# Down weights of 32 experts: from SyncE's DMA queue to ScalarE's

## The chip, the cores and the metric

One core of a Trainium2 chip runs the whole program in one launch. The metric is the device time in microseconds (us), the median of three runs; the profile is of one execution more.

## What the kernel must compute

One layer of a hybrid encoder for 384 tokens (256 of a prompt, 8 x 16 of running streams; 16 meta tokens besides): an input projection, a gated short convolution and a state-space mixer, an output projection with a residual add, and then a mixture of experts, which is all that the change touches:

```
pc = softmax(t @ w_coarse)                 # 4 groups, the best one is taken
wk = softmax(top2 of t @ w_fine in that group) * pg
hg = t @ w_gate[e];  hu = t @ w_up[e]      # 32 experts: (2048, 256) each
act = silu(hg) * hu * gate
out = act @ w_down[e]                      # (256, 2048)
```

Every expert's gate, up and down weights are float32, 2 MB each, so 6 MB an expert and 192 MB in all. Each token goes to two experts, 24 tokens to an expert on average.

## The kernel before

The program is written engine by engine: each engine has its own list of instructions, in order, and counting semaphores between them. The first 935 us or so hold the layer up to the router. Then comes the expert loop, e = 0 to 31, some 17 us each.

Weights of one expert come as six loads of 1 MB into six buffers, mraw[0] to mraw[5]: gate and up for the first half of the 2048 input features (0, 1), gate and up for the second half (2, 3), and the two halves of the down weights (4, 5). Each buffer exists once, so the load for the next expert can go out only when the current contents have been read. All six are issued by SyncE in a fixed order (lines 513 to 543): `load_g` waits until VectorE has finished with the buffer (`mlo`), `load_d` waits for TensorE's down products of the former expert, the first half on `dn_half`, the second on `dn_done`. In the steady loop the order is gate/up 0 and 1 of expert e+1, down 0 and 1 of expert e-1, gate/up 2 and 3 of expert e+1. A wait in this list holds up everything behind it.

Gate and up weights are split into a rounded part and a rest: ScalarE copies the raw buffer into mHg (`mhi_`, line 811), VectorE subtracts and writes mLg (`mlo_`, line 1820). TensorE multiplies both (`gate_up`, line 1209). Down weights are read by TensorE straight from the buffer (`down`, line 1229), eight products per half.

TensorE's order for expert e (`body`, line 1233): transpose the activations of e-1, gate_up(e) in two halves, transpose the tokens of e+1, down(e-1). ScalarE's order (`body`, line 857): copy the finished output of e-2 out of PSUM (`y_out`, tile yo, line 830), the transposed activations of e-1 (`ah`, tile aT, line 824), weight copies 0 and 1 of e+1, the sums of e (`low_part`, tile gu, line 836), tokens of e+1 (`xh`), silu of e, weight copies 2 and 3 of e+1. GpSimd gathers an expert's tokens and scatters its outputs by indirect DMA. ScalarE's DMA queue is used for small loads and for the four stores of vbuf (line 786) that precede the loop.

After the loop the last outputs are scattered, gathered again per token, added, normalised and stored.

Of the kernel before, what the change touches and what calls it, by code (L numbers as in the profile page):

```python
# [48 lines left out]
def build(nc, ins, outs):  # L49
# [15 lines left out]
    NE = w_gate.shape[1]  # L65
# [17 lines left out]
    with ctx:  # L83
# [3 lines left out]
        def sem(name):  # L87
            return ctx.enter_context(nc.semaphore(name))
# [116 lines left out]
        mraw = [mraw_a[:, x, :] for x in range(2)] + [mraw_b[:, x, :] for x in range(4)]  # L205
# [127 lines left out]
        m_in = [sem(f"m_in{s}") for s in range(MRAW)]  # L333
        mhi, mlo = sem("mhi"), sem("mlo")
        gu_half, gu_full, dn_done = sem("gu_half"), sem("gu_full"), sem("dn_done")
# [3 lines left out]
        dn_half = sem("dn_half")  # L339
# [15 lines left out]
        def ge(eng, s, v):  # L355

            if not (isinstance(v, int) and v <= 0):
                eng.wait_ge(s, v)
# [68 lines left out]
        XT += [(P, x_prompt[0][i * P:(i + 1) * P, :], L + i * P) for i in range(x_prompt.shape[1] // P)]  # L427
        XT += [(NB * L, x_sample.rearrange("b j d -> (b j) d"), NPC * L)]
        XR = [(src, c0) for _, src, c0 in XT[1:]]
        assert len(XT) == QX and NB * L == P and x_prompt.shape[1] % P == 0  # L430
        assert [c0 for _, c0 in XR] == [L + q * TQ for q in range(Q)]

        w_in_v = w_in[0].rearrange("(k p) n -> p k n", p=P)
# [6 lines left out]
        w_down_v = w_down[0].rearrange("e (k p) n -> e p k n", p=P)  # L440
# [17 lines left out]
        def _(sp):  # L458
# [10 lines left out]
            for i, (n, src, _) in enumerate(XT):  # L469
                sp.dma_start(xt[0:n, i, :], src).then_inc(x_in[i], 16)  # L470
# [42 lines left out]
            def load_g(e, i):  # L513

                src = (w_up_v if i % 2 else w_gate_v)[e][i // 2]
                ge(sp, mlo, 4 * (e - 1) + i + 1)
                sp.dma_start(mraw[i].rearrange("p (i m) -> p i m", i=2), src).then_inc(m_in[i], 16)

            def load_d(e, k):
                ge(sp, dn_done if k else dn_half, e)  # L520
                sp.dma_start(mraw[4 + k], w_down_v[e][:, k, :]).then_inc(m_in[4 + k], 16)

            sp.wait_ge(ml_done, 4)
# [5 lines left out]
            for k in range(2):  # L529
                load_d(0, k)  # L530
# [1 line left out]
                for i in range(4):  # L532
                    load_g(e, i)
            with sp.Fori(2, NE - 1) as e:
                for i in range(2):
                    load_g(e + 1, i)
                for k in range(2):
                    load_d(e - 1, k)
                for i in range(2, 4):
                    load_g(e + 1, i)  # L540
            for e in range(NE - 2, NE):
                for k in range(2):
                    load_d(e, k)

            sp.wait_ge(mlo, 4 * NE)
            sp.wait_ge(dn_done, NE)
# [36 lines left out]
        def _(act):  # L583
# [220 lines left out]
            def mhi_(e, i):  # L804

                act.wait_ge(m_in[i], e * 16 + 16)
                if i < 2:
                    ge(act, gu_half, e)
                else:
                    ge(act, gu_full, e)  # L810
                act.activation(mHg[:, i, :], mraw[i], ACT.Copy).then_inc(mhi, 1)  # L811

            def xh(e):

                for b in range(2):
                    act.wait_ge(xg_tr, e * 2 + b + 1)
                    act.activation(xT[:, UK * b:UK * (b + 1), 0:C],
                                   PS[:, 2 + b, :].rearrange("p (k c) -> p k c", k=UK)[:, :, 0:C],
                                   ACT.Copy).then_inc(xh_done, 1)

            def ah(e):
                act.wait_ge(a_tr, e + 1)
                ge(act, dn_done, e)
                act.activation(aT[:, :, 0:C], PS[:, 1, 0:2 * CM].rearrange("p (k c) -> p k c", k=2)[:, :, 0:C],  # L824
                               ACT.Copy).then_inc(ah_done, 1)

            def y_out(e):
                act.wait_ge(dn_done, e + 1)
                ge(act, yo_out, e * 16)
                act.activation(yo[0:C, :].rearrange("p (n c) -> p n c", n=4), PS[0:C, 4:8, :],  # L830
                               ACT.Copy).then_inc(yo_done, 1)

            def low_part(e):
                act.wait_ge(gu_full, e + 1)
                ge(act, am_done, e)
                act.activation(gu[0:C, :], PS[XL:XL + C, 0, 0:2 * DE], ACT.Copy).then_inc(cp_done, 1)

            def slot_scales(e):
                act.activation(scl[0:C, :], sct[0:C, e, :], ACT.Copy).then_inc(scl_done, 1)

            def silu(e):
                act.wait_ge(gs_done, e + 1)
                act.wait_ge(scl_done, e + 1)
                act.activation(sg[0:C, :], gu[0:C, 0:DE], ACT.Silu, scale=scl[0:C, 0:1]).then_inc(silu_done, 1)
# [11 lines left out]

            def body(e, first, second, last):
                if not (first or second):
                    y_out(e - 2)
                if not first:  # L860
                    ah(e - 1)
                if not last:
                    for i in range(2):
                        mhi_(e + 1, i)
                low_part(e)
                if first:
                    act.wait_ge(sct_done, 1)
                slot_scales(e)
                if not last:
                    xh(e + 1)  # L870
                silu(e)
                if not last:
                    for i in range(2, 4):
                        mhi_(e + 1, i)

            body(0, True, False, False)
            body(1, False, True, False)
            act.wait_ge(v_out, 16 * NOB)
            with act.Fori(2, NE - 1) as e:
                body(e, False, False, False)  # L880
            body(NE - 1, False, False, True)
            y_out(NE - 2)
            ah(NE - 1)
            y_out(NE - 1)


# [38 lines left out]
        def _(pe):  # L925
# [24 lines left out]
            def x_columns(k):  # L950

                if k == 0:
                    pe.wait_ge(xn_done, QX)
                if k == 2:
                    pe.wait_ge(ptr_read, 1)
                if k == UK:
                    pe.wait_ge(xn_done, QX + 2)
                ge(pe, ul_done, k - 3)
                for i, (n, _, c0) in enumerate(XT):
                    ins = pe.transpose(PS[:, B_X + k % 4, c0:c0 + n], xt[0:n, i, k * P:(k + 1) * P],  # L960
                                       ident[0:n, 0:n])
                ins.then_inc(xtr, 1)
# [1132 lines left out]
```

## Time and profile before

| | |
|---|---|
| median of 3 runs | 1583.95 us (1583.47 to 1584.68) |
| the profiled execution | 1584.01 us, its span 1582.1 us |
| TensorE busy | 1470.3 us (93%) |
| VectorE / ScalarE / GpSimd busy | 951.2 / 679.3 / 424.4 us |
| SyncE's DMA queue (q1) | 321.80 MB, 58.4% of 16 engines |
| GpSimd's DMA queue (q0) | 15.96 MB, 2.7% |
| ScalarE's DMA queue (q10) | 4.99 MB, 1.0% |
| chain that ended last | TensorE 54%, DMA 26%, VectorE 13% |

The page cuts the span into 40 slices of some 40 us. In its DMA line, tenths of the mean busy share of the 16 DMA engines, the slices before the expert loop show 3 to 4, and those of the loop 9, which stands for 90% or more; in its GB/s line they show 100 to 150 and 363 to 385. Busy shares of the whole span are thus averages over two stages with different limits, and the stage that the change touches must be read by itself.

### The profile page before, as it was taken

How to read it: one execution, taken by the hardware profiler on the slowest of the kernel's cores; microseconds unless marked ns; L12 is line 12 of the kernel's file. 1: busy time of each engine (PE TensorE's matmuls, PEld its weight loads, DVE VectorE, ACT ScalarE, POOL GpSimd, SP SyncE). 2: the span in 40 equal slices, each digit the busy share in tenths (PEclk: the TensorE clock that was granted, in tenths of full speed). 3: DMA queues.
4: the chain of work that ended last, by engine and by line, in shares of the span. 5: the costliest groups of instructions: out<-in, count | busy, mean ns of one | idle time of the engine just before them, and what ended most of it. 6: DMA issues, size and time to landing. Idle time of an engine off the chain costs nothing.

```text
span 1582.1 us, 20135 instructions
## 1 busy us (share of the span) xinstructions
PE 1470.3 (93%) x7310; PEld 1155.8 (73%) x7310; DVE 951.2 (60%) x1231; ACT 679.3 (43%) x660; POOL 424.4 (27%) x560
## 2 busy tenths in 40 slices
PE   5999999999999999999999976999999898999993
PEld 4999899989999999999978864545544454454541
DVE  7779768899486343333444437665666666566524
ACT  6323322332322232222322254766666666666631
POOL 1399999939910000000000002111111111111100
PEclk9999999999999999999999986999999999999996
DMA  8334333333434346334344436999999999999955
GB/s 227 102 103 133 107 103 111 109 106 110 131 109 131 124 124 221 119 120 133 126 140 153 175 150 224 363 382 385 378 371 384 380 368 367 372 369 378 367 190 239
DMA packets 167231, 343.50 MB, mean 217 GB/s; under 512 B 25442, under 2 KB 112674, under 8 KB 155256
## 3 DMA queue, kind: packets, MB, share of 16 engines
q1 hardware_dynamic: 154672, 321.80, 58.4%
q0 software_dynamic: 5632, 15.96, 2.7%
q10 hardware_dynamic: 6872, 4.99, 1.0%
q8 instruction: 37, 0.61, 0.2%
q14 instruction: 18, 0.15, 0.0%
HBM read 336.89 MB, written 20.50 MB: 226 GB/s over the span
## 4 chain that ended last, share of the span: by engine, by line
PE 54%; DMA 26%; DVE 13%; ACT 5%; issue 2%; SPq 0%; POOL 0%; DVEq 0%; ACTq 0%; POOLq 0%
PE PS L1001 37%; DMA mraw_b<-w_up 23%; PE PS L1121 8%; DVE mLg L1820 4%; ACT mHg L811 4%; DVE spL L1317 2%; PE PS L1229 2%; PE PS L1209 1%; PE PS L981 1%; PE PS L1018 1%; DMA vbuf<-xt 1%; PE PS L960 1%; DMA xt<-x_sample 1%; PE PS L1030 1%; DVE tmp L1655 0%
## 5 line engine op out<-in xcount | busy, mean ns | idle before, releaser
L1001 PE MATMUL PS<-uHL,spH 128*128 128x384 f32 (+1 forms) x1984 | 517.4, 342 | 1.7 <-ACT tmp L735 1.0
L1317 DVE TENSOR_TENSOR spL<-raw,spH 128x2048 fp32r<-128x2048 f32 x100 | 236.9, 2369 | 270.9 <-ACT spH L601 269.6
L1001 PEld LDWEIGHTS PS<-uHL,spH 128*128 128x128 f32 x1984 | 360.1, 188 | 16.6 <-issue 14.5
L601 ACT ACTIVATE spH<-raw 128x2048 fp32r<-128x2048 f32 x100 | 191.4, 1914 | 392.8 <-PE PS L1001 297.5
L1001 PE MATMUL PS<-uHL,spL 128*128 128x384 f32 (+1 forms) x992 | 336.8, 340 | 0.0
L1209 PE MATMUL PS<-mHg,xT 128*128 128x512 f32 x512 | 212.8, 416 | 38.3 <-DVE mLg L1820 38.2
L1229 PE MATMUL PS<-mraw_b,aT 128*68 128x512 f32 x512 | 226.6, 596 | 2.0 <-ACT aT L824 2.0
L1820 DVE TENSOR_TENSOR mLg<-mraw_b,mHg 128x2048 fp32r<-128x2048 f32 x64 | 146.3, 2291 | 136.5 <-ACT mHg L811 136.5
L1209 PE MATMUL PS<-mLg,xT 128*64 128x512 f32 x512 | 207.4, 405 | 0.0
L1001 PEld LDWEIGHTS PS<-uHL,spL 128*128 128x128 f32 x992 | 187.3, 189 | 0.0
L1820 DVE TENSOR_TENSOR mLg<-mraw_a,mHg 128x2048 fp32r<-128x2048 f32 x64 | 143.9, 2288 | 62.2 <-ACT mHg L811 61.7
L1209 PEld LDWEIGHTS PS<-mHg,xT 128*128 128x128 f32 x512 | 100.4, 196 | 96.2 <-DVE mLg L1820 49.4
L811 ACT ACTIVATE mHg<-mraw_b 128x2048 fp32r<-128x2048 f32 x64 | 121.9, 1910 | 112.5 <-DMA mraw_b<-w_gate 63.0
L1229 PEld LDWEIGHTS PS<-mraw_b,aT 128*68 128x68 f32 x512 | 69.1, 140 | 133.9 <-issue 129.2
L1001 PE MATMUL PS<-tHL,spH 128*128 128x384 f32 x512 | 130.3, 335 | 0.3 <-DVE spL L1317 0.3
L811 ACT ACTIVATE mHg<-mraw_a 128x2048 fp32r<-128x2048 f32 x64 | 118.9, 1906 | 24.0 <-PE PS L1209 23.5
L2013 POOL DMA_INDIRECT ybuf<-yo,ids x32 | 30.4, 950 | 308.7 <-ACT yo L830 298.0
L1121 PE MATMUL PS<-spH,mHL 128*128 128x512 f32 x384 | 98.8, 393 | 1.1 <-DVE spL L1317 1.1
L1001 PEld LDWEIGHTS PS<-tHL,spH 128*128 128x128 f32 x512 | 92.5, 188 | 1.1 <-issue 1.1
L1209 PEld LDWEIGHTS PS<-mLg,xT 128*64 128x64 f32 x512 | 71.6, 140 | 21.1
L1001 PE MATMUL PS<-tHL,spL 128*128 128x384 f32 x256 | 85.7, 335 | 0.0
L1121 PEld LDWEIGHTS PS<-spH,mHL 128*128 128x128 f32 x384 | 71.2, 188 | 15.9 <-issue 1.5
(329 smaller groups left out, 1655.8 us busy)
## 6 DMA issues: line engine op xcount, KB each, us to landing
raw<-w_in SPq DMA_DIRECT2D x64, 1024.0 KB, 5.8
mraw_b<-w_down SPq DMA_DIRECT2D x64, 1024.0 KB, 11.9
mraw_a<-w_gate SPq DMA_DIRECT2D x32, 1024.0 KB, 12.2
mraw_a<-w_up SPq DMA_DIRECT2D x32, 1024.0 KB, 12.7
mraw_b<-w_gate SPq DMA_DIRECT2D x32, 1024.0 KB, 13.3
mraw_b<-w_up SPq DMA_DIRECT2D x32, 1024.0 KB, 13.4
raw<-w_o SPq DMA_DIRECT2D x16, 1024.0 KB, 5.0
raw<-w_conv_out SPq DMA_DIRECT2D x8, 1024.0 KB, 5.5
```

Of the source, the lines that this page charges most:

```text
L601: act.activation(spH[:, s, :], raw[:, s, :], ACT.Copy).then_inc(hi_done, 1)
L811: act.activation(mHg[:, i, :], mraw[i], ACT.Copy).then_inc(mhi, 1)
L960: ins = pe.transpose(PS[:, B_X + k % 4, c0:c0 + n], xt[0:n, i, k * P:(k + 1) * P], ident[0:n, 0:n])
L981: ins = pe.matmul(PS[:, m, 0:T], PT[w][:, n, c + m * P:c + (m + 1) * P], uHL[:, a, k, :], start=k == 0 and (w, a) == (0, 0), stop=k == KD ...
L1001: ins = pe.matmul(PS[:, b + m, 0:rhs.shape[3]], PT[w][:, s, k * UW + m * P:k * UW + (m + 1) * P], rhs[:, a, k0 + k, :], start=first and k ...
L1018: pe.matmul(PS[:, b, 0:T], BT[32 * s:32 * s + 32, ft, c, :], xs[32 * s:32 * s + 32, ft, :], start=True, stop=True).then_inc(bu_done, 1)
L1121: ins = pe.matmul(PS[:, b + q, :], mHL[:, a, 4 * kk + k, q * P:(q + 1) * P], PT[w][:, w_s, k * OW:(k + 1) * OW], start=kk == 0 and k == 0 ...
L1209: ins = pe.matmul(PS[0:m, 0, 0:2 * DE], xT[:, half * UK + k, 0:m], MG[w][:, 2 * half:2 * half + 2, k * DE:(k + 1) * DE], start=half == 0 a ...
L1229: ins = pe.matmul(PS[0:CM, 4 + c, :], aT[:, k, :], mraw[4 + k][:, c * 512:(c + 1) * 512], start=k == 0, stop=k == 1)
L1317: dve.tensor_tensor(spL[:, s, :], raw[:, s, :], spH[:, s, :].bitcast(F32), ALU.subtract).then_inc(lo_done, 1)
L1820: TT(mLg[:, i, :], mraw[i], mHg[:, i, :].bitcast(F32), ALU.subtract).then_inc(mlo, 1)
L2013: pool.indirect_dma_start(out=ybuf[:, :], out_offset=bass.IndirectOffsetOnAxis(ap=ids[0:C, 0:1], axis=0), in_=yo[0:C, :], in_offset=None, ...
```

## The change

`load_d` leaves SyncE's list from expert 1 on (expert 0 stays, without a wait). ScalarE gets a `load_d` of its own, which waits until all down products of the former expert are done, and then issues both halves. It stands at the head of ScalarE's body(e) for expert e-1, ahead of `y_out`, and once more behind the loop for the last expert. SyncE's list in the loop is then the four gate and up loads of e+1.

```diff
             def load_d(e, k):
-                ge(sp, dn_done if k else dn_half, e)
                 sp.dma_start(mraw[4 + k], w_down_v[e][:, k, :]).then_inc(m_in[4 + k], 16)
...
             with sp.Fori(2, NE - 1) as e:
-                for i in range(2):
+                for i in range(4):
                     load_g(e + 1, i)
-                for k in range(2):
-                    load_d(e - 1, k)
-                for i in range(2, 4):
-                    load_g(e + 1, i)
-            for e in range(NE - 2, NE):
-                for k in range(2):
-                    load_d(e, k)
...
+            def load_d(e):
+                act.wait_ge(dn_done, e)
+                for k in range(2):
+                    act.dma_start(mraw[4 + k], w_down_v[e][:, k, :]).then_inc(m_in[4 + k], 16)
+
...
             def body(e, first, second, last):
                 if not (first or second):
+                    load_d(e - 1)
                     y_out(e - 2)
...
             body(NE - 1, False, False, True)
+            load_d(NE - 1)
             y_out(NE - 2)
             ah(NE - 1)
             y_out(NE - 1)
```

## Rows read from the trace of the kernel before

**Rows 1.** Stretches of 50 us: busy us per engine, clock, DMA share, GB/s.
```profile
core 0: us, PE busy (x) PEld busy (x) DVE busy (x) ACT busy (x) POOL busy (x), PEclk, DMA share, GB/s
...
1200.00:1250.00 50.00, 46.09 (x180) 24.12 (x179) 30.65 (x24) 33.00 (x30) 6.99 (x12) 1.00 1.01 376
```

**Rows 2.** DMA of 1000 to 1500 us: all packets; issues, KB, us to landing.
```profile
DMA packets 43144, 188.11 MB, mean 376 GB/s; under 512 B 5848, under 2 KB 5848, under 8 KB 34520
...
mraw_b<-w_down SPq DMA_DIRECT2D x56, 1024.0 KB, 12.0
```

**Rows 3.** The chain of waits in order of time: start, us, what.
```profile
1029.30 1.92 ACT mHg L811
...
1211.56 13.38 DMA mraw_b<-w_up
...
1511.94 1.93 ACT mHg L811
```

**Rows 4.** Waits (total us, times, longest): SyncE 1000 to 1540, TensorE to 1500.
```profile
SPq L521 <- PE PS L1229: 183.4, 60, 11.0
...
PE PS L1209 <- DVE mLg L1820: 38.2, 21, 3.9
...
PEld PS L1229 <- DMA mraw_b<-w_down: 0.3, 1, 0.3
```

**Rows 5.** Timeline of one expert: start, us, engine, line, what, idle time before.
```profile
1203.24 3.77 SPq L521 DMA_DIRECT2D mraw_b<-w_down  x2
...
1207.29 1.92 ACT L811 ACTIVATE mHg<-mraw_b 128x2048 fp32r<-128x2048 f32 x1 [1.88 <-DMA mraw_b<-w_up]
...
1209.11 1.85 ACT L830 ACTIVATE yo<-PS 52x2048 f32<-52x2048 f32 x1
...
1215.58 0.59 ACT L836 ACTIVATE gu<-PS 52x512 f32<-52x512 f32 x1 [0.86 <-PE PS L1209]
...
1216.89 7.08 PE L1229 MATMUL PS<-mraw_b,aT 128*68 128x512 f32 x16
```

**Rows 6.** Timeline of ScalarE in one of the first experts.
```profile
1001.78 3.72 ACT L811 ACTIVATE mHg<-mraw_a 128x2048 fp32r<-128x2048 f32 x2 [1.82 <-PE PS L1209]
```

**Rows 7.** Timeline: two of the four vbuf stores in ScalarE's queue.
```profile
879.07 0.38 ACTq L786 DMA_DIRECT2D vbuf<-xt  x1
...
938.11 0.37 ACTq L786 DMA_DIRECT2D vbuf<-xt  x1
```

**Rows 8.** DMA queues (packets, MB, share) of 879 to 880, 941 to 942, 942 to 948.
```profile
q10 hardware_dynamic: 4, 0.01, 2.0%
...
q10 hardware_dynamic: 10, 0.02, 5.2%
...
q1 hardware_dynamic: 255, 1.90, 79.0%
q10 hardware_dynamic: 252, 0.52, 22.1%
```

**Rows 9.** Stretches of 4 us, columns as in rows 1.
```profile
1464.00:1468.00 4.00, 4.00 (x24) 2.75 (x22) 3.23 (x2) 3.08 (x4) 0.87 (x2) 1.00 0.89 363
...
1216.00:1220.00 4.00, 4.00 (x19) 1.77 (x18) 3.41 (x5) 1.81 (x5) 1.18 (x2) 1.00 0.96 384
```

**Rows 10.** Timeline of the loop's end, SyncE's queue and ScalarE.
```profile
1523.66 3.76 SPq L521 DMA_DIRECT2D mraw_b<-w_down  x2
...
1527.10 1.87 ACT L830 ACTIVATE yo<-PS 52x2048 f32<-52x2048 f32 x1 [5.02 <-PE PS L1229]
1528.87 0.24 ACT L824 ACTIVATE aT<-PS 128x104 f32<-128x104 f32 x1
```

**Rows 11.** Line 521, the issues of 1523.66 and 1527.1 alone: landing times.
```profile
DMA to landing us min/median/max: 4.6/4.6/4.6
...
DMA to landing us min/median/max: 4.7/4.7/4.7
```

**Rows 12.** The chain of waits, the last expert's down products.
```profile
1529.16 7.10 PE PS L1229 x16
```

## The prediction

> **What bounds the kernel now.** I read the table of stretches first. In the expert loop (about 1000 to 1500 us) the 16 DMA engines are busy for the whole of a 50 us stretch (share 1.01), while TensorE works 46.1 of the 50, VectorE 30.7 and ScalarE 33.0 [rows 1]. Over all 500 us the queues move 188.11 MB, 376 GB/s, and a down half takes 12.0 us from issue to landing [rows 2], against 4.6 us when nothing stands ahead of it [rows 11]: it stands in line behind other loads. So the loop is bound by transfers.
>
> The chain of waits says the same. From expert to expert it is: the last up half lands, ScalarE copies it, VectorE subtracts, SyncE issues the next one, and that is under way for 13.38 us [rows 3]. The copies that begin this link stand at 1029.30 and 1511.94 with 27 experts between them [rows 3]: 17.88 us each. TensorE alone could go faster; it waits for split weights in 21 of some 27 experts, 38.2 us, 1.4 us an expert on average [rows 4].
>
> SyncE's queue waits 183.4 us for down products (line 521) [rows 4]. That looks like the stall that the change takes away, but it is a wait of an issuer while the engines are full, and by itself it costs nothing.
>
> **The change part by part.**
>
> Bytes: six loads of 1 MB per expert before and after, gathers and scatters the same. With the engines full the period stays 17.88 us, unless they run dry or the weights come late. So the loop itself is 0, and I look for what moves around it.
>
> *Gate and up loads in SyncE's queue.* They no longer wait for the former down products. What that can give back at most is the time in which the engines are not full. Of the 125 stretches of 4 us from 1000 to 1500, 19 have a share of 0.96 or less, from 0.89 to 0.96 [rows 9], some 0.06 on average missing: 19 x 4 x 0.06 = about 5 us. Not all of it stems from this wait, and where it does, the queue holds other loads. I take 0, and -5 as the end.
>
> *Down loads move to ScalarE.* Let T be the end of the fourth weight copy of body(e), 1207.29 + 1.91 = 1209.20 [rows 5]. Before, SyncE issued the first half at 1203.24, as soon as the first half of the former down products was done, and the second 3.4 us later [rows 5]. Now both are issued after T, since ScalarE gets to them only there, and after all eight former products. The first half goes out 6 us later, the second 2.6 us later. The added wait itself stops nobody: the yo copy that follows waits for the same semaphore, and at 1209.11 it starts with no idle time [rows 5].
>
> *The issue on ScalarE.* One takes 0.38 us there [rows 7], two 0.8; the loop's address arithmetic has no row for this engine, so I allow 1.2. Behind it are queued the yo copy, the aT copy, the first two weight copies of the next expert and the copy into gu, on which TensorE's next but one step hangs. The gu copy waits 0.86 us for TensorE [rows 5], and in the first experts, where TensorE sets the pace, the weight copies wait 1.82 us [rows 6]. That covers about all of it; without this cover it would be at most 0.3 us per expert, 8 us. I take 0.
>
> *Do the down weights still come in time?* TensorE starts with the first half at 1216.89 and needs the second half of 7.08 us later, at 1220.4 [rows 5]: T+7.7 and T+11.2. Two rows bound the start of a ScalarE transfer. Alone, the vbuf store issued at 879.07 has its first packets before 880: 0.9 us [rows 7, 8]. Behind four SyncE loads, the one of 938.11 shows its first ten packets in 941 to 942: some 3.6 us [rows 7, 8]. Once both queues run, packets alternate: 255 of SyncE's queue and 252 of ScalarE's in the same 6 us, though one kind has 7.4 KB and the other 2 KB on average [rows 8]. A down row is 8 KB, a gate or up run 4 KB, so a down load gets two thirds of the 405 GB/s of that stretch ((1.90 + 0.52) MB in 6 us), 270 GB/s: 3.9 us per half. For the finish I take what 4.6 us alone leaves beyond 0.9 us of start and 2.6 us at 405 GB/s: 1.1 us. With 0.2 us to the first issue the halves land at T+6.1 and T+10.0 at best, T+8.8 and T+12.7 at worst. The second half is thus between 1.2 us early and 1.5 us late. At T there are two or three loads ahead in SyncE's queue, not four, so I take a start of 2.6 us: T+11.7, 0.5 us late. In the 21 experts where TensorE waits for split weights anyway this is swallowed; in the other 6 it isn't: 6 x 0.45 = 2.7 us (bounds 0 and 6 x 1.5 = 9).
>
> The Trainium skill (DMA: Bandwidth & Descriptors, Specifications) gives a first byte after about 0.6 us for transfers issued from SyncE or ScalarE. By that figure the second half would be early, this term 0 and the sum 2.7 us. The trace differs: 0.9 us alone and 3.6 us behind a full queue, so I go by the rows.
>
> *The end of the loop.* This one has no cover. The last expert's first down half was issued at 1523.66, in the middle of the down products before it, and landed 4.6 us later, at 1528.3; its products began at 1529.16, just after the yo and aT copies of 1527.10 and 1528.87 [rows 10 to 12]. Now it goes out after all products, at 1527.2, and lands, at the 4.7 us that the second half took [rows 11], at 1531.9. The second half follows 2.6 us of transfer later, 1534.5, before it is needed (1531.9 + 3.55). ScalarE's copies, later by 1.2 us, would be done at 1530.3, so the load decides: 1531.9 - 1529.16 = +2.7 us, all of it on the path to the end, since scatter, second gather and final norm follow. Bounds: +1.2 (only the issues count) and +3.5 (a start some 0.8 us later).
>
> Sum: 2.7 + 2.7 = +5.4 us against the profiled execution's 1584.01 us (span 1582.1 us): 1589.4 us. The median of the runs is 1583.95 us, so 1589.3.
>
> **The rivals.**
>
> *Down weights late everywhere (slower still).* Should the two queues share by bytes instead of packets, a half takes 1.049 MB / 0.203 = 5.2 us, and with the late start the second lands at T+0.2+3.6+10.4+1.1 = T+15.3. With 3.5 us of products after it the slots come free at T+18.8, past the 17.88 us: a loop of its own, 0.9 us longer, over some 25 experts +23 us, with the end 1610. It decides from a landing at T+14.4 on. For it: the 3.6 us, and the store of 938.11 had to wait until SyncE's first loads were through. Against it: the equal count of packets.
>
> *The freed queue fills the gaps (not slower).* SyncE's gate and up loads go out up to 2 us earlier where down products finish late, the 5 us of missing share come back, and down weights are never late: -5 + 2.7 = -2.3, 1581.7 us; with the end hidden too, 1579. It decides when the gaps [rows 9] stem from this queue. For it: 60 waits of line 521 [rows 4]. Against it: the share is 1.01 on average [rows 1], and ScalarE's later issue leaves fewer loads in line.
>
> *Two queues move more.* With both busy the engines moved 405 GB/s, in the loop 376 [rows 2, 8]. Were the loop to reach 405, 483 us would shrink by 7%, 34 us: about 1555. Against it: that stretch has no gathers or scatters, and share 1.01 says the engines are full.
>
> The Trainium skill speaks against this rival (DMA: Bandwidth & Descriptors, Rules for kernel authors): issuing from several engines brings no bandwidth, as all use the same 16 DMA engines. The packet counts, where one queue gave way to the other, agree [rows 8].
>
> **How the numbers follow.** Forecast (late at the end, now and then in the loop): 0.56, own range 1584 to 1597. Late everywhere: 0.14. Gaps filled: 0.22. More moved: 0.08. A measurement tells 0.2%, 3.2 us, from no change. Of the forecast's 0.56, 0.45 lie above 1587.2 and 0.11 within; of the gaps' 0.22, 0.09 lie below 1580.8 and 0.13 within. Slower 0.45 + 0.14 = 0.59, same 0.24, faster 0.09 + 0.08 = 0.17. The range takes in the forecast's bounds, most of the gaps and the nearer part of late everywhere: 1579 to 1604.
>
> **What would show it.** Right: share and GB/s of 1000 to 1500 as before, and the chain's period near 17.9 us; down loads (ScalarE's queue) issued within 1 us after the fourth weight copy, landing in 8 to 12 us; a few waits of line 1229 for w_down, where before there was one of 0.3 us [rows 4]; TensorE's waits for mLg smaller by as much; 2.7 us between the yo copy's end and the last expert's down products. Wrong: a period below 17.5 us, a share clearly lower, waits for w_down in nearly every expert (late everywhere), or an end of the loop that is no longer than before.

## The result: 0.5% slower

| | time (us) | ratio to before, 95% interval |
|---|---|---|
| before | 1583.95 (1580.7 to 1584.68) | |
| changed | 1592.35 (1590.09 to 1594.75) | 1.0054 [1.004, 1.0068] |
| changed, once more beside other kernels | 1591.24 (1589.87 to 1592.66), before 1583.98 | 1.0043 [1.003, 1.0056] |

Forecast were 1589.3 us and a range of 1579 to 1604: the sign and the place were right, the loss of 8.4 us (7.3 the second time) was larger than the 5.4 us of the sum. The profiled execution took 1594.75 us, the longest of the five; its span is 1592.8.

**The loop.** The stretch that answers to [rows 1], columns as there, and the DMA of 1000 to 1500 us that answers to [rows 2]:

```profile
1200.00:1250.00 50.00, 47.59 (x194) 24.99 (x192) 32.25 (x24) 32.80 (x32) 6.42 (x11) 1.00 0.97 368
```

```profile
DMA packets 42896, 186.70 MB, mean 373 GB/s; under 512 B 5816, under 2 KB 5816, under 8 KB 34400
...
q1 hardware_dynamic: 30367, 117.09, 61.1%
q10 hardware_dynamic: 8064, 58.72, 29.9%
...
mraw_b<-w_down ACTq DMA_DIRECT2D x54, 1024.0 KB, 10.0
```

The same 500 us as one stretch, before and changed:

```profile
1000.00:1500.00 500.00, 461.82 (x1856) 248.09 (x1855) 310.51 (x224) 324.34 (x308) 71.61 (x113) 0.99 1.00 376
1000.00:1500.00 500.00, 460.18 (x1840) 241.92 (x1839) 310.48 (x225) 326.37 (x308) 76.05 (x112) 0.99 0.97 373
```

The down loads are now in q10, a third of the bytes, and land in 10.0 us instead of 12.0 (11.6 in the second profile of the changed kernel). Yet the engines move 373 GB/s in place of 376, and their share is 0.97 where it was 1.00. Of the chain that answers to [rows 3], two links (start, us, what):

```profile
1031.92 1.92 ACT mHg L803
...
1482.40 1.92 ACT mHg L803
```

And from the timeline of ScalarE the copy of the last up half:

```profile
1515.54 1.91 ACT L803 ACTIVATE mHg<-mraw_b 128x2048 fp32r<-128x2048 f32 x1 [1.52 <-DMA mraw_b<-w_up]
```

From 1031.92 to 1515.54 there are 27 experts again: 17.91 us each, against 17.88. So the loop's period hardly moved, and the way from 1029.30 to 1031.92 had been lost before that (0.5 of these 2.6 us ahead of the loop: the last vbuf store begins at 938.60 instead of 938.11). The other 2.1 us went in the first experts of the loop; the copy of 1031.92 stands 1.93 us waiting for its load, that of 1029.30 before stood 0.96 us.

TensorE's waits (total us, times, longest) from 1024 to 1500, which answer to [rows 4]:

```profile
PE PS L1208 <- DVE mLg L1819: 25.8, 20, 2.5
PE PS L1228 <- DMA mraw_b<-w_down: 13.0, 21, 1.6
```

Here a reader can see why a new wait need not cost its length: 13.0 us of waiting for down weights came, but 12.4 us of waiting for split weights went. What TensorE waits for was exchanged, its sum is 38.8 us instead of 38.2.

Two ScalarE timelines answer to [rows 5] and [rows 6]; the first is of an expert in the steady loop, the second of one of the first experts:

```profile
1482.40 1.91 ACT L803 ACTIVATE mHg<-mraw_b 128x2048 fp32r<-128x2048 f32 x1 [3.20 <-DMA mraw_b<-w_up]
1482.84 0.83 ACTq L822 DMA_DIRECT2D mraw_b<-w_down  x2
1484.22 1.85 ACT L827 ACTIVATE yo<-PS 52x2048 f32<-52x2048 f32 x1
```

The other expert:

```profile
998.76 0.90 ACTq L822 DMA_DIRECT2D mraw_b<-w_down  x2
999.78 1.88 ACT L827 ACTIVATE yo<-PS 52x2048 f32<-52x2048 f32 x1 [2.02 <-issue]
1001.56 0.24 ACT L816 ACTIVATE aT<-PS 128x104 f32<-128x104 f32 x1
1002.55 3.72 ACT L803 ACTIVATE mHg<-mraw_a 128x2048 fp32r<-128x2048 f32 x2 [0.76 <-PE PS L1208]
```

In the expert of the steady loop both issues go out while the fourth weight copy still runs, and the yo copy follows it with no gap; from 1024 to 1500 the issues hold it up in 4 experts, 4.1 us in all. In the first experts they delay the yo copy, and the wait of the weight copies behind it shrinks from 1.82 to 0.76 us, but is still there: for these copies the cover held.

**The end.** Three views answer to [rows 10 to 12]. The first is the timeline of TensorE:

```profile
1531.86 0.29 PE L1218 MATMUL PS<-ident,act__98 68*128 68x68 f32 x2
1536.85 9.70 PE L1228 MATMUL PS<-mraw_b,aT 128*68 128x512 f32 x16 [4.70 <-DMA mraw_b<-w_down]
```

The timeline of ScalarE and its queue:

```profile
1532.06 0.82 ACTq L822 DMA_DIRECT2D mraw_b<-w_down  x2
1532.98 1.87 ACT L827 ACTIVATE yo<-PS 52x2048 f32<-52x2048 f32 x1 [5.93 <-PE PS L1228]
```

And stretches of 5 us, columns as in [rows 1]:

```profile
1530.00:1535.00 5.00, 2.15 (x7) 0.70 (x5) 0.00 (x0) 2.01 (x2) 0.00 (x0) 1.00 0.39 123
1535.00:1540.00 5.00, 3.15 (x4) 1.01 (x5) 0.00 (x0) 0.00 (x0) 0.92 (x1) 0.54 0.82 341
1540.00:1545.00 5.00, 5.00 (x10) 1.54 (x9) 0.00 (x0) 0.00 (x0) 0.18 (x1) 0.78 0.01 3
```

The last expert's loads go out at 1532.06, after all products before them, and TensorE waits 4.70 us for the first. The distance from the former products' end to the start of the last ones is 1536.85 - 1532.06 = 4.8 us; before it was 1529.16 - 1527.10 = 2.1: the 2.7 us of the forecast. What it did not have is the next number: the 16 products take 9.70 us instead of 7.10. After the wait the granted clock is 0.54 in the mean, close to the lower of the two levels (1.2 of 2.4 GHz), and comes back only during the products. From 1536.85 to 1546.55 its mean is 0.73, and 0.73 x 9.70 = 7.1 us: the clock accounts for all of the difference. A late second half doesn't: it was issued at 1532.4, landed 6.9 us later, at 1539.3, and even at full clock is needed only at 1536.85 + 3.55 = 1540.4. In the second profile of the changed kernel the products take 9.22 us after 4.77 us of waiting.

### The profile page after: what moved, and what is told of

Its sections match the earlier page's. It is cut to its first block, busy times and chain, and to the rows that moved or that the text cites. A ratio compares the mean times of both kernels' runs of the same rounds, so it can differ in the third digit from the quotient of the medians.

```text
span 1592.8 us, 20108 instructions
## 1 busy us (share of the span) xinstructions
PE 1476.3 (93%) x7310; PEld 1154.2 (72%) x7310; DVE 949.6 (60%) x1231; ACT 681.7 (43%) x660; POOL 430.6 (27%) x560
## 4 chain that ended last, share of the span: by engine, by line
PE 44%; DMA 27%; POOL 15%; DVE 7%; ACT 4%; issue 2%; SPq 0%; DVEq 0%; ACTq 0%; POOLq 0%
PE PS L1000 29%; DMA mraw_b<-w_up 23%; PE PS L1120 8%; DVE mLg L1819 4%; ACT mHg L803 4%; POOL work L379 3%; POOL work L381 3%; POOL st L382 2%; POOL st L383 2%; PE PS L1228 2%; PE PS L1208 1%; PE PS L980 1%; DMA mraw_b<-w_down 1%; POOL work L398 1%; POOL work L396 1%
## 5 line engine op out<-in xcount | busy, mean ns | idle before, releaser
L1228 PE MATMUL PS<-mraw_b,aT 128*68 128x512 f32 x512 | 234.7, 604 | 19.5 <-DMA mraw_b<-w_down 19.2
L2006 POOL DMA_INDIRECT xg<-vbuf,idg x32 | 42.5, 1327 | 155.7 <-PE PS L1197 144.0
## 6 DMA issues: line engine op xcount, KB each, us to landing
mraw_b<-w_gate SPq DMA_DIRECT2D x32, 1024.0 KB, 13.5
```

What stands on the lines that cost most here:

```text
L1228: ins = pe.matmul(PS[0:CM, 4 + c, :], aT[:, k, :], mraw[4 + k][:, c * 512:(c + 1) * 512], start=k == 0, stop=k == 1)
L2006: pool.indirect_dma_start(out=xg[0:C, :], out_offset=None, in_=vbuf[:, :], in_offset=bass.IndirectOffsetOnAxis(ap=idg[0:C, 0:1], axis=0), ...
```

## Experiments

Two theories were set against each other. **L**: the loss is the later issue, most of it at the end. **Q**: it is made in the loop by the second queue and the issues on ScalarE. From experiment 5 on the expectations set four reasons for the loop's part against each other. **G**: later issue leaves the DMA engines short of loads at times. **I**: the issues delay ScalarE. **W**: TensorE waits for late down weights. **F**: the engines are full whatever is issued when. Each ratio is to runs of the kernel before on the same chip.

**1. The last expert back to SyncE.**

```diff
 # changed kernel, SyncE, behind the loop
+            for k in range(2):
+                ge(sp, dn_done if k else dn_half, NE - 1)
+                load_d(NE - 1, k)
 # ScalarE
-            load_d(NE - 1)
             y_out(NE - 2)
```

> The changed kernel, but the last expert's two down halves go back to SyncE (first half after the first half of the down products before it, second after all). Theory L (the loss is the later issue of the down loads, most of it at the end of the loop, where the last expert's products begin 2.8 us later and then run 9.7 instead of 7.1 us at a lower clock after a 4.7 us wait): 5.4 us of the 8.4 come back, about 1587 us, ratio to before 1.002; the last expert's 16 products take 7.1 us again. Rival Q (the loss is made in the loop by the second queue and by the issues on ScalarE, the end only inherits it): no change, about 1592 us.

Measured: 1586.34 us against 1583.1, 1.002 [1.0011, 1.0029]. The end's part is worth 1.0043 - 1.002 to 1.0054 - 1.002, 3.6 to 5.4 us; 3.2 us (1.7 to 4.6) are left. One detail missed: the products took 8.78 us, not 7.1, though they waited only 1.98 us, as long as before (timeline of TensorE):

```profile
1530.57 8.78 PE L1231 MATMUL PS<-mraw_b,aT 128*68 128x512 f32 x16 [1.98 <-ACT aT L820]
```

So from this run alone up to 1.7 of the 3.2 us may lie in the end and not in the loop. A measure of the loop that is free of the end follows in the section on the prediction.

**2. Only the last expert late.**

```diff
 # kernel before: SyncE loads expert NE-2 as before, NE-1 no more; ScalarE, behind its loop
+            act.wait_ge(dn_done, NE - 1)
+            for k in range(2):
+                act.dma_start(mraw[4 + k], w_down_v[NE - 1][:, k, :]).then_inc(m_in[4 + k], 16)
             y_out(NE - 2)
```

> The kernel before, with one thing of the change alone: the last expert's two down halves are issued by ScalarE after all down products of the former expert. Theory L: 2.8 us later start and 2.6 us for the slower products, 1584 + 5.4 = 1589.4 us, ratio 1.0034. Rival Q: the loop is untouched, so 1584 us, ratio 1.000.

Measured: 1587.65 us, 1.0029 [1.0019, 1.004], so +4.6 us with the loop untouched. Its profile has the same picture, a wait for the weights and then slow products (timeline of TensorE):

```profile
1529.12 8.75 PE L1231 MATMUL PS<-mraw_b,aT 128*68 128x512 f32 x16 [4.66 <-DMA mraw_b<-w_down]
```

4.6 us here and 3.2 us in the run above make 7.8: the two parts add up to the change. L holds for the end; the rest is where Q had it, in the loop, but not yet why.

**3. The first half early, still in ScalarE's queue.**

```diff
 # changed kernel: load_d(e, k) waits for dn_half (k = 0) or dn_done (k = 1)
                 if not last:
                     mhi_(e + 1, 2)
+                if not first:
+                    load_d(e, 0)
                 if not last:
                     mhi_(e + 1, 3)
```

> The changed kernel, both halves still in ScalarE's queue and as many issues on ScalarE, but the first half goes out as soon as the first half of the former down products is done (between the third and the fourth weight copy), the second as in the change. Theory L: the first half is early again, so the waits of line 1228 for w_down (13.0 us in 27 experts) shrink to under 3 us, and the last expert starts as before: 1584 to 1586 us. Rival Q: queue and issues are the same as in the change, so the loop keeps its 3 us and more: 1587 us or above.

Measured: 1585.44 us, 1.0015 [1.0006, 1.0024]. Most of the loss is gone, with the same queue and as many issues, and w_down waits too (0.2 us). The last expert's products wait for the aT copy (2.41 us), not for weights, and take 7.08 us. But 2.3 us stay, which is no clear gain on the 3.2 us of experiment 1, where only the end was put back: what this run shows to be gone is the end's part. TensorE now waits 22.6 us for the activations (line 1221), as ScalarE stands at the new wait.

**4. One queue, both halves late.**

```diff
 # kernel before
             def load_d(e, k):
-                ge(sp, dn_done if k else dn_half, e)
+                ge(sp, dn_done, e)
```

> The kernel before with all loads in SyncE's queue in the old order, but the first down half waits for all former down products, like the second. Theory L: the end loses 5.4 us as in the change without any second queue, and the loop little (the first half goes out 3.5 us later): 1589 to 1592 us, ratio 1.0035 to 1.005. Rival Q: no second queue, so at most 1585 us, ratio under 1.001.

Measured: 1594.99 us, 1.0071 [1.0057, 1.0085], +11.9 us: later than expected, and the clearest answer to Q. Without any second queue the late issue costs more than the change did. TensorE's waits from 1024 to 1560:

```profile
PE PS L1209 <- DVE mLg L1820: 37.5, 16, 3.5
PE PS L1229 <- DMA mraw_b<-w_down: 4.8, 1, 4.8
```

Down weights are late once, at the end. In the loop it is the transfers that got slower: 372 GB/s and a share of 0.97 from 1000 to 1500, and the copy of the last up half comes 579.9 us after the last vbuf store's issue, against 573.8 before and 576.9 in the changed kernel:

```profile
1518.74 1.91 ACT L811 ACTIVATE mHg<-mraw_b 128x2048 fp32r<-128x2048 f32 x1 [0.68 <-DMA mraw_b<-w_up]
```

So the loss needs no second queue: a first half that goes out some 3 us later is enough to slow the loop.

**5. Two sets of down buffers.** 16 KB per partition beside tile yo are free in the loop; ScalarE's load_d then fetches expert e instead of e-1, at the same place and on the same event.

```diff
-            def load_d(e):
-                act.wait_ge(dn_done, e)
+            def load_d(e, par):
+                ge(act, dn_done, e - 1)
                 for k in range(2):
-                    act.dma_start(mraw[4 + k], ...
+                    act.dma_start(mraw[4 + 2 * par + k], ...
```

> The changed kernel with a second set of buffers for the down weights: at the same place of ScalarE's list, and with the same wait, the halves of expert e instead of e-1 are issued, so that they have one expert more to land, the last ones too. Rival W (the loss is TensorE waiting for late down weights, in the loop and at the end): all of it comes back, 1583 to 1584 us, no waits for w_down. Theory G: the end's 5 us come back and the waits for w_down vanish, but the loads go out at the same moments, so the DMA share of 1000 to 1500 stays at 0.97 to 0.98 and the loop keeps some 3 us: about 1586 us.

Measured: 1586.17 us against 1583.98, 1.0014 [1.0004, 1.0023], share 0.98. TensorE waits for no down weights at all (36.8 us for split weights and 0.8 for activations is all there is), and still 2.2 us are missing. Here too the last products take 8.78 us after 1.98 us of waiting, so up to 1.7 of the 2.2 us may be the end's. But the copy of the last up half comes 574.2 us after the last vbuf store's issue, later than in any profile of the loop before (571.4 to 573.8): late weights are not all that the loop's part consists of.

**6. Four issues instead of two.** The first try split each down load in two halves of 64 partitions:

```diff
+                    for h in range(2):
-                    act.dma_start(mraw[4 + k], w_down_v[e][:, k, :])...
+                        act.dma_start(mraw[4 + k][64 * h:64 * h + 64, :], w_down_v[e][64 * h:64 * h + 64, k, :])...
```

> The changed kernel, each 1 MB down load cut into two of 64 partitions (rows of 8 KB as before): four issues per expert on ScalarE in place of two, the same bytes and the same packets. Theory G (the loop loses because the down loads go out late and the DMA engines run low in between; the issue itself is hidden): as the changed kernel within 2 us. Rival I (the instructions on ScalarE push back its copies): twice the issues, so the loop's loss of about 3 us doubles, the changed kernel + 3 us or more.

Measured: 1795.51 us, 1.1339 [1.1311, 1.1368]. Neither theory had that; it says nothing on issues, since the loads themselves became slow (last section). The second try adds tiny loads instead (and a wait for those of the expert before):

```diff
                     act.dma_start(mraw[4 + k], w_down_v[e][:, k, :]).then_inc(m_in[4 + k], 16)
+                    act.dma_start(spare[0:16, k, :], w_down_v[e][0:16, k, 0:128]).then_inc(sp_in, 16)
```

> The changed kernel with a second, tiny load (16 partitions of 512 B, into memory that nobody reads) behind each down half on ScalarE: four issues per expert in place of two, no more bytes to speak of. Theory G (the issue on ScalarE is hidden): within 2 us of the changed kernel, 1589 to 1594 us. Rival I (the issues push back ScalarE's copies and so make the loop's loss of about 3 us): that loss doubles, 1594 us or more.

Measured: 1592.36 us against 1582.84, 1.0059 [1.0044, 1.0074], which can't be told from the changed kernel (1.0054, 1.0043). The copy of the last up half comes 574.8 us after the last vbuf store's issue, within the 574.1 to 576.9 of the changed loop, where a doubled loss would have put it at 578 or so: the issues are not where the loop's 3 us are. The timeline of ScalarE shows where the cover ends:

```profile
1479.78 1.92 ACT L805 ACTIVATE mHg<-mraw_b 128x2048 fp32r<-128x2048 f32 x1 [3.18 <-DMA mraw_b<-w_up]
1480.29 0.34 ACTq L825 DMA_DIRECT2D mraw_b<-w_down  x1
1480.72 0.39 ACTq L826 DMA_DIRECT2D spare<-w_down  x1
1481.27 0.34 ACTq L825 DMA_DIRECT2D mraw_b<-w_down  x1
1481.70 0.41 ACTq L826 DMA_DIRECT2D spare<-w_down  x1
1482.23 1.87 ACT L831 ACTIVATE yo<-PS 52x2048 f32<-52x2048 f32 x1 [0.54 <-issue]
```

Two issues fit behind the running copy, four push the yo copy back by 0.54 us, and in 26 experts together by 24.8 us.

**7. Rows of 4 KB.** Each down load cut by columns (`mraw[4 + k][:, 1024 * h:1024 * h + 1024]`), all else as in the first try of 6.

> As the run with four issues, but each down load is cut by columns: rows of 4 KB, twice as many packets. If the queues share packet by packet, down loads get a half in place of two thirds of the engines while both queues run, the second half lands some 2.5 us later, waits of line 1228 for w_down rise from 13 us in 27 experts to 40 us or more, and the time to the changed kernel + 5 to 25 us. If they share by bytes, it is the same as the run with four issues.

Measured: 1621.83 us, 1.0227 [1.0206, 1.0247], waits for w_down 47.7 us from 1020 to 1500: packet by packet, with a price above the range (+31 us on the changed kernel beside it; some of it may be the four issues). One microsecond with both queues busy, of the changed kernel (1469 to 1470); packets, MB, share:

```profile
q10 hardware_dynamic: 37, 0.28, 67.9%
q1 hardware_dynamic: 35, 0.14, 35.4%
```

And of this one (1213 to 1214):

```profile
q1 hardware_dynamic: 58, 0.23, 60.1%
q10 hardware_dynamic: 53, 0.18, 44.1%
```

The packets are even in both; with rows of 8 KB down loads get two thirds of the bytes, with 4 KB a half. This is the rival "late everywhere", brought about: ahead of the yo copy, where it waits for the former products and then makes the four issues, ScalarE stands 137.6 us from 1024 to 1500.

**8. More loads under way.** If the loop lost because too little is under way, more should gain. The kernel before with a second pair of buffers for the first half of gate and up:

```diff
 # kernel before, SyncE: gb(i, par) picks the buffer, one wait an expert earlier
-                ge(sp, mlo, 4 * (e - 1) + i + 1)
+                ge(sp, mlo, 4 * (e - (2 if i < 2 else 1)) + i + 1)
```

> The kernel before (all loads in SyncE's queue) with a second pair of buffers for the first half of the gate and up weights, so that these two loads go out some 6 us earlier and more loads are under way at any time. Theory G (loads under way set how much of the engines' time is used): the opposite of the change, share of 1000 to 1500 at 1.01 or more, 376 GB/s becomes 379 or more, 1579 to 1582 us. Rival F (the engines are full as it is; what slowed the changed kernel's loop was late weights): 1584 us, no change, the loads only stand in line longer.

Measured: 1587.01 us against 1582.84, 1.0022 [1.0012, 1.0033], 373 GB/s, share 0.99. These loads do go out earlier (landing in 15.6 to 18.5 us instead of 12.3 to 12.8), but stand in line, and the kernel is slower, not faster; the copy of the last up half comes at 576.8 us after the last vbuf store's issue. So theory G of these runs falls as I had put it, and with it my explanation of the loop's part; F, by which nothing should change, doesn't fit either.

**9. TensorE kept busy in the last wait.**

```diff
             at_(NE - 1)
+            for c in range(9):
+                pe.matmul(PS[0:TQ, 2, :], ident[0:TQ, 0:TQ], htok[0:TQ, 0, 0:512], start=True, stop=True)
             down(NE - 1)
```

> The changed kernel with nine products that nobody reads (128x512, the identity and a row of htok, into a free PSUM bank) between the last transpose and the last expert's down products, so that TensorE works while it waits for the late first half. If the 9.7 us of those 16 products are due to a lower granted clock after the 4.7 us wait: clock 1.0 in that stretch, 7.1 us, and 1.5 to 2.6 us less than the changed kernel, 1589 us (ratio to before 1.003). If they are due to the second half landing late, nothing changes: 1591.5 us (1.0045 or more).

Measured: 1591.12 us against 1583.03, 1.0043 [1.003, 1.0057]: no gain. The profile shows why. TensorE's timeline:

```profile
1529.30 7.94 PE L1256 MATMUL PS<-htok,ident 128*128 128x512 f32 x18
1537.08 7.03 PE L1228 MATMUL PS<-mraw_b,aT 128*68 128x512 f32 x16
```

The stretch of 1535 to 1540 us:

```profile
1535.00:1540.00 5.00, 5.00 (x13) 1.81 (x12) 0.00 (x0) 0.00 (x0) 0.18 (x1) 1.00 0.31 126
```

I had sized the filling wrongly: each product counts as two, so 18 ran for 7.94 us, some 3 us longer than the wait. The clock is granted in full (1.00 where the changed kernel had 0.54), and the last products take 7.03 us instead of 9.70; but they start 7.6 us after the former products' transpose (1537.08 - 1529.47) instead of 4.7, and that ate the gain. With four such products in the kernel before (2.0 us wait),

> The kernel before with four such products in its 2.0 us wait for the copies ahead of the last down products. The profile of before shows full clock there, three profiles of variants with the same wait 8.8 us in place of 7.1: if that happens in part of the executions, up to 1.5 us less than before, otherwise the same: ratio 0.999 to 1.000.

came 1583.41 us against 1583.03, 1.0001 [0.9992, 1.001], the same. These filled too much as well: 8 products ran for 3.65 us, and the last ones start 1.3 us later after the transpose than before (3.3 for 2.0 us). So this run doesn't tell whether the kernel before has slow last products in some of its executions.

No version beat the kernel before.

## Why the prediction was right, and where it was too small

- **Bound by transfers; the freed queue gives nothing.** Right. The period is 17.91 us, SyncE's queue waits for nothing but VectorE, and no variant with a free SyncE queue came out faster than before.
- **The issue on ScalarE costs nothing.** Right but for a few experts, and with less needed than assumed: the issues run beside the fourth copy. The loads so go out 1.0 to 1.5 us before T (1484.31 there), not 0.2 us after it.
- **Start and sharing of the two queues.** Right in kind: packets alternate and a down load gets two thirds. The loads of 1482.84 show no packet before 1486, a start of 3.2 us, within the 0.9 to 3.6 us; those two land at 1490.8 and 1495.1 (8.0 us after the first issue, 11.8 us after that of 1483.3), T+6.5 and T+10.8, for the second of which T+11.7 had been taken.
- **Late down weights in the loop, +2.7 us.** The size came out, 3.2 us in experiment 1, but by luck, since the reason was another. TensorE did wait 13.0 us for them, and in 21 of some 27 experts, not in 6, which comes near to one of the prediction's own signs of being wrong; but it waited nearly as much less for split weights, and with two sets of buffers and no such wait 2.2 us stayed. What the loop lost can be read where several profiles have the same loop (the copies of the last up half of the fifth and of the last expert, us after the last vbuf store's issue, and the share of 1000 to 1500):

  | loop | profiles | fifth | last | share |
  |---|---|---|---|---|
  | before | before, exp. 2, second kernel of exp. 9 | 91.2, 90.1, 90.8 | 573.8, 571.7, 571.4 | 1.00, 1.00, 1.00 |
  | changed | changed, once more, exp. 1, first kernel of exp. 9 | 93.3, 92.9, 92.0, 92.2 | 576.9, 574.6, 574.1, 576.1 | 0.97, 0.98, 0.98, 0.97 |

  The rows do not overlap. In the mean the changed loop is 3.1 us later at its end, and 1.9 of them are lost by the fifth expert, where the waits counted from 1024 on have hardly begun. What goes with the loss is a lower share of the DMA engines (0.97 or 0.98 in the changed kernel and in experiments 1, 3, 4 and 5), the second of the prediction's signs of being wrong; as a size it misleads, since 2 to 3% of 500 us are 10 to 15 us. Why the engines have less to do is not settled: experiment 4 says later issue of the first half lowers the share and slows the loop, experiment 8 that earlier issue of other loads doesn't raise it. One profile more or less moves the last copy by over 2 us with the same loop, so the single profiles of experiments 3, 5 and 8 place their loops only roughly.
- **The end, +2.7 us.** The term that was too small. The later start is 2.7 us, as forecast, but the products behind it run 1.7 to 2.6 us longer at a lower clock (8.75 us in experiment 2, 9.22 and 9.70 in the changed kernel), and experiment 2 puts the whole at 4.6 us (3.0 to 6.3). I had priced a wait of TensorE by its length alone. The trace of before had the sign of it on its chain of waits, the chain that [rows 3] are from, where 16 products of gate and up take 3.75 us once, and 5.55 us behind a wait of 2.60 us for split weights:

```profile
997.94 3.75 PE PS L1209 x16
...
1482.33 5.55 PE PS L1209 x16
```

  In these 5.55 us the granted clock is 0.69 in the mean, and 0.69 x 5.55 = 3.8 us.
- **The rivals.** None of the three came in this change; "late everywhere" came in experiment 7. The price of "two queues move more" was added up wrongly: 1584 less 34 us is 1550, not 1555.

## What to carry to other kernels

A load that is issued later, but whose lateness is covered in the steady loop, is late where no next turn covers it: check the last turn first, and price a wait there with the slower clock behind it. Moving loads to another issuer's queue neither added bandwidth nor freed this kernel, whose engines are full; what counted was at which event a load may go out. And a new wait in the list is no loss by itself: look which other wait became shorter.

## What the runs showed of the hardware

- **Loads of 64 partitions.** The first try of experiment 6 moved the same bytes in the same row size with 64 instead of 128 partitions per load, and the loop fell to 275 GB/s while the engines looked full (share 0.99). Its DMA of 1000 to 1500:

```profile
DMA packets 32313, 137.58 MB, mean 275 GB/s; under 512 B 5010, under 2 KB 5010, under 8 KB 26032
...
q1 hardware_dynamic: 22334, 86.11, 52.7%
q10 hardware_dynamic: 6707, 43.97, 40.8%
```

  43.97 MB in 40.8% of 16 engines over 500 us are 13.5 GB/s per engine, against 24.5 of the changed kernel run beside it (58.90 MB in 30.0%). The Trainium skill (DMA: Bandwidth & Descriptors, Rules for kernel authors) advises one transfer of 128 partitions, since two of disjoint halves share the same engines. That the halves also ran at little more than half the rate per engine is what this run adds.
- **Start of a transfer.** Alone, a store from ScalarE's queue (879.07) shows its first packets after 0.7 to 0.9 us, behind a full queue of SyncE a store (938.11) after some 3.6 us and a load (1482.84) after 3.2 us, though the queues are separate.
- **TensorE's clock at the end.** Whether 16 products take 7.1 or 8.8 us after a wait of 2.0 us differed between profiles of kernels whose end is alike (before: 7.1, and experiment 3 after 2.4 us; experiments 1, 5 and 8: 8.8). What decides it is open. After 4.6 to 5.0 us of waiting they took 8.5 to 9.7 us in all six profiles (changed twice, experiments 2, 4 and 7, second kernel of 6).
